# Normalising rows before or inside the transposes: three turns of X in a two-block transformer kernel

### What does this kernel compute?

```python
def rms_norm(x, g):
    xf = x.astype(jnp.float32)
    y = xf * lax.rsqrt(jnp.mean(xf * xf, axis=-1, keepdims=True) + EPS)
    return (y * g.astype(jnp.float32)).astype(x.dtype)
...
def first_block(...):
    h = rms_norm(x, g_mix)              # turn 0, then products with w_in
    ...
    x = x + y @ w_out
    h = rms_norm(x, g_ffn)              # turn 1, then products with w_pq
    x = x + peer(h, ...)
    return rms_norm(x, g_final)         # turn 2
def second_block(x, c, ...):
    h = x * (1.0 + scale) + shift       # (turn 2) then products with a_in_w
    ...
    x = _layer_norm(ALPHA * x + (1.0 + gate) * y, ln_g, ln_b)   # turn 3, then kv_w
```

### Which lines change?

In turns 0, 1 and 2 the diagonal matrices go. VectorE still takes the reciprocal of the root; then ScalarE (tt = 0) and VectorE (tt = 1) each scale four pieces of 128x512. Turns 0 and 1 write the scaled rows to space that is free there (aa, rr) and turn 2 scales X in place. TensorE transposes after each piece, with an identity. The pieces stand among the evacuations of the turned tiles, at c = 0, 1, 4 and 8. The spare products between the pieces stay those of turn 3 alone. Behind turn 2, a later multiplication of X by a row leaves out the scale that X now has.

```diff
+        def turn_source(n):
+            if n >= 2:
+                return X
+            return (aa, rr)[n][:, :, :, :].rearrange("p d c s -> p d (c s)")
+
+        def piece_columns(c):
+            return slice(PIECE_AT[c] * 512, PIECE_AT[c] * 512 + 512)
...
-            def turn(n, by=None):
+            def turn(n):
                 for c in range(KC):
                     if c >= 8:
                         pe.wait_ge(xt_lo_done, KC * n + c - 7)
-                    if n == 3 and c % 4 == 0:
-                        spare_products(8 if c else 28, c % 8, st_hi[:, 0, :])
-                        pe.wait_ge(sem("x_normed"), c // 4 + 1)
-                        pe.wait_ge(sem("x_normed_too"), c // 4 + 1)
+                    if c % 4 == 0:
+                        if n == 3:
+                            spare_products(8 if c else 28, c % 8, st_hi[:, 0, :])
+                        pe.wait_ge(sem("x_normed"), 4 * n + c // 4 + 1)
+                        pe.wait_ge(sem("x_normed_too"), 4 * n + c // 4 + 1)
                     for tt in range(TT):
-                        o, x = PS[:, c % 8, tt * P:tt * P + P], X[:, tt, c * P:c * P + P]
-                        if by:
-                            last = pe.matmul(o, x, by(tt), start=True, stop=True)
-                        else:
-                            last = pe.transpose(o, x, ident)
+                        last = pe.transpose(PS[:, c % 8, tt * P:tt * P + P],
+                                            turn_source(n)[:, tt, c * P:c * P + P], ident)
                     last.then_inc(xt_turned, 1)
...
-            pe.wait_ge(sem("diag_done"), 1)
-            turn(0, lambda tt: diag[:, tt, :])
+            turn(0)
...
# scalar engine, called before the evacuation of each tile c
+            def rows_normed(n, c):
+                if c == 0:
+                    act.wait_ge(sem("rows_scale"), n + 1)
+                if c in PIECE_AT:
+                    act.activation(turn_source(n)[:, 0, piece_columns(c)], X[:, 0, piece_columns(c)], ACT.Identity,
+                                   scale=stat[:, 12:13]).then_inc(sem("x_normed"), 1)
...
# vector engine, called before the low part of each tile c
+            def rows_scale(n):
+                dve.wait_ge(sem("rms_root"), n)
+                link(dve.reciprocal(stat[:, 12:14], stat[:, 2:4]))
+                dve.sem_inc(sem("rows_scale"), 1)
+
+            def rows_normed(n, c):
+                if c in PIECE_AT:
+                    dve.tensor_scalar(turn_source(n)[:, 1, piece_columns(c)], X[:, 1, piece_columns(c)], stat[:, 13:14],
+                                      None, ALU.mult).then_inc(sem("x_normed_too"), 1)
...
-            row_norms(1)
+            rows_scale(1)
             def first_low(c):
+                rows_normed(0, c)
                 if c % 4 == 3:
                     low(0, c // 4)
...
             def last_low(c):
+                rows_normed(1, c)
                 if c == 8:
                     low(f + 7, 3)
...
             def last_down_work(c):
+                rows_normed(2, c)
                 if c == 8:
                     low(FIRST_BODY["xbc"], 3)
...
-                dve.scalar_tensor_tensor(X[:, tt, :], X[:, tt, :], rstd3[:, tt:tt + 1],
-                                         row[:, :], ALU.mult, ALU.mult).then_inc(sem("x3_done"), 1)
+                dve.tensor_tensor(X[:, tt, :], X[:, tt, :], row[:, :], ALU.mult).then_inc(sem("x3_done"), 1)
```

More of the change, by code:

```diff
@@ L809, in _ @@
             spare_products(22, 7)
-            pe.wait_ge(sem("diag_done"), 2)
+            pe.wait_ge(sem("diag_done"), 1)
             for c in range(LC):
@@ L832, in _ @@
             pe.wait_ge(sem("x1_done"), 1)
-            pe.wait_ge(sem("diag_done"), 3)
-            turn(1, lambda tt: diag[:, tt, :])
+            turn(1)
             turned_blocks("w_pq", act_free, ACT_BLOCKS["w_pq"], 1)
@@ L997, in _ @@
             spare_products(28, 4)
-            pe.wait_ge(sem("diag_done"), 4)
-            turn(2, lambda tt: diag[:, tt, :])
+            turn(2)
             def step_and_modulation():
@@ L1498, in _ @@
             high(f + 7, 3)
-            turned(1, lambda c: pc[:, PC["g_ffn"] + c:PC["g_ffn"] + c + 1])
+            turned(1, lambda c: pc[:, PC["g_ffn"] + c:PC["g_ffn"] + c + 1], ahead=lambda c: rows_normed(1, c))
             bodies("w_pq", lambda i, b: act.activation(
@@ L1596, in _ @@
             act.wait_ge(sem("gain_done"), 1)
-            balanced(2, gain, mod[:, 0:KC])
+            balanced(2, gain, mod[:, 0:KC], lambda c: rows_normed(2, c))
             act.sem_inc(sem("conv_read"), 2)
@@ L2095, in _ @@
             dve.tensor_tensor(stat[:, 0:2], stat[:, 0:2], stat[:, 14:16], ALU.add).then_inc(sem("sums_added"), 1)
-            row_norms(3)
+            rows_scale(3)
             def last_low(c):
+                rows_normed(1, c)
                 if c == 8:
@@ L2363, in _ @@
                 .then_inc(sem("gain_done"), 1)
-            row_norms(4)
-            link(dve.tensor_copy(rstd3, stat[:, 12:14]))
+            rows_scale(4)
             dve.wait_ge(sem("gain_done"), 1)
             def last_down_work(c):
+                rows_normed(2, c)
                 if c == 8:
@@ L2629, in rows_applied @@
                 dve.wait_ge(sem("rows_loaded"), 48)
-                dve.wait_ge(sem("x_normed"), 4)
-                dve.wait_ge(sem("x_normed_too"), 4)
+                dve.wait_ge(sem("x_normed"), 16)
+                dve.wait_ge(sem("x_normed_too"), 16)
                 link(dve.tensor_tensor(X[:, tt, :], X[:, tt, :], a_rows[:, 0, :], ALU.mult))
```

### What did one profiled run look like?

One profiled execution on the slowest core, in us unless ns is written; L12 is line 12 of the kernel. 1 busy time (PEld: TensorE's weight loads), 2 busy tenths in 40 slices (PEclk: granted clock), 3 DMA queues, 4 the chain that ended last, 5 costly groups with the idle time before them and its releaser, 6 DMA issues.

```text
span 3259.1 us, 64800 instructions
## 1 busy us (share of the span) xinstructions
PE 3208.9 (98%) x22152; PEld 2946.2 (90%) x22152; DVE 2372.4 (73%) x3842; ACT 1578.0 (48%) x2226; POOL 650.9 (20%) x635
## 2 busy tenths in 40 slices
PE   9999999999999999999999999999999999999997
PEld 8888999999889998899878889999998879988996
DVE  6665468499778997799999775434898877555556
ACT  4755444433454344433444556545766444344443
POOL 1050038200111001100000115886221111100000
PEclk9999999999999999999999999999999999999999
DMA  6435556666787678866655884666776877766444
GB/s 214 146 104 163 173 164 182 190 214 214 247 264 224 214 221 260 264 202 210 202 177 180 263 262 144 185 188 197 241 235 193 290 263 233 247 200 187 149 136 155
DMA packets 185940, 667.86 MB, mean 205 GB/s; under 512 B 24193, under 2 KB 24417, under 8 KB 184529
## 3 DMA queue, kind: packets, MB, share of 16 engines
q1 hardware_dynamic: 149984, 545.91, 54.0%
q0 software_dynamic: 35824, 120.19, 11.9%
HBM read 663.83 MB, written 2.18 MB: 204 GB/s over the span
## 4 chain that ended last, share of the span: by engine, by line
PE 91%; DVE 5%; ACT 2%; issue 1%; DMA 0%; DVEq 0%; ACTq 0%; SPq 0%
PE PS L564 16%; PE PS L566 16%; PE PS L565 16%; PE PS L924 7%; PE PS L928 7%; PE PS L926 7%; PE PS L642 2%; PE PS L641 2%; PE PS L643 2%; PE PS L1106 2%; PE PS L1108 2%; PE PS L1110 2%; PE PS L879 1%; DVE w_lo L1797 1%; PE PS L801 1%
## 5 line engine op out<-in xcount | busy, mean ns | idle before, releaser
L1281 ACT ACTIVATE w_hi<-raw 128x1024 fp32r<-128x1024 f32 x1032 | 1093.0, 1060 | 1500.8 <-PE PS L566 847.0
L1797 DVE TENSOR_TENSOR w_lo<-raw,w_hi 128x1024 fp32r<-128x1024 f32 x872 | 1065.5, 1224 | 563.1 <-ACT w_hi L1281 556.9
L564 PE MATMUL PS<-xt_hi,w_hi 128*128 128x256 f32 x4608 | 1324.8, 287 | 6.0 <-DVEq L1929 2.1
L565 PE MATMUL PS<-xt_lo,w_hi 128*128 128x256 f32 x4608 | 1305.8, 283 | 0.0
L566 PE MATMUL PS<-xt_hi,w_lo 128*128 128x256 f32 x4608 | 1305.4, 283 | 0.0
L564 PEld LDWEIGHTS PS<-xt_hi,w_hi 128*128 128x128 f32 x4608 | 885.7, 192 | 15.9 <-issue 12.9
L565 PEld LDWEIGHTS PS<-xt_lo,w_hi 128*128 128x128 f32 x4608 | 886.3, 192 | 0.4
L566 PEld LDWEIGHTS PS<-xt_hi,w_lo 128*128 128x128 f32 x4608 | 885.8, 192 | 0.0
L475 POOL TENSOR_TENSOR w_lo<-raw,w_hi 128x1024 fp32r<-128x1024 f32 x160 | 393.3, 2470 | 361.2 <-ACT w_hi L1281 234.9
L924 PE MATMUL PS<-w_hi,st_hi 128*128 128x512 f32 x1024 | 401.9, 393 | 0.3
L928 PE MATMUL PS<-w_lo,st_hi 128*128 128x512 f32 x1024 | 398.8, 389 | 0.0
(11 more groups left out here) (404 smaller groups left out, 3483.8 us busy)
## 6 DMA issues: line engine op xcount, KB each, us to landing
raw<-in_u_emb SPq DMA_DIRECT2D x256, 512.0 KB, 3.8
raw<-in_v_emb SPq DMA_DIRECT2D x256, 512.0 KB, 4.5
ada<-in_ada_w POOLq DMA_DIRECT2D x240, 256.0 KB, 4.5
raw<-in_xbc SPq DMA_DIRECT2D x96, 512.0 KB, 3.7
raw<-in_z SPq DMA_DIRECT2D x80, 512.0 KB, 3.7
raw<-in_q SPq DMA_DIRECT2D x64, 512.0 KB, 3.6
raw<-in_a_out SPq DMA_DIRECT2D x64, 512.0 KB, 4.5
raw<-in_k SPq DMA_DIRECT2D x48, 512.0 KB, 4.4
```

Of the source, the lines that this page charges most:

```text
L564: pe.matmul(o, w_h, x_h, start=start, stop=False, skip_group_check=True)
L565: pe.matmul(o, w_h, x_l, start=False, stop=False, skip_group_check=True)
L1281: act.activation(w_hi[:, u, :], raw[:, u, :], ACT.Copy).then_inc(hi_done, 1)
L1797: dve.tensor_tensor(w_lo[:, u, :], raw[:, u, :], w_hi[:, u, :].bitcast(F32), ALU.subtract)\
```

### How fast was the old version?

| | before |
|---|---|
| median of 3 executions | 3260.49 us (3260.39 to 3261.94) |
| the profiled execution's own time, its span | 3260.77 us, 3259.1 us |
| PE busy, PEld busy | 3208.9 us (98%), 2946.2 us (90%) |
| DVE busy, ACT busy | 2372.4 us (73%), 1578.0 us (48%) |
| the chain that ended last, by engine | PE 91%, DVE 5%, ACT 2% |
| L661, products with diag in turns 0 to 2 | 192 instructions, 275 ns median |
| L663, transposes in turn 3 | 32 instructions, 273 ns median |
| L1797, w_lo, the low part of a weight tile, on DVE | 872 instructions, 1224 ns mean |

### What was expected?

Outside the turns TensorE was taken to bound the kernel, so the start of the weight products behind each turn counts. The terms 1.8 + 1.2 + 1.9 + 2.6 = 7.5 us gave 3268.0 us, range 3264.0 to 3271.5 us.

### What happened to the run time?

The kernel needs nearly the same time, 0.20% more.

The changed kernel takes 3267.72 us (median; 3264.99 to 3271.05) against 3260.39 us for the kernel before, taken beside it (3255.24 to 3263.71). The ratio is 1.0020 with an interval of 1.0013 to 1.0026, so the change costs 7.3 us, with an interval of about 4.2 to 8.5 us. The profiled execution took 3265.39 us, with a span of 3263.7 us, 2.3 us under the median.

What follows compares the result with a forecast made beforehand.

Steps and rivals of the forecast that it cites:

- weight products that begin later: Behind turns 0, 1 and 2: scaling pieces on ScalarE and VectorE delay the first weight products, 1.8 + 1.2 + 1.9 us.
- Turns 1 and 2: First weight products late by 1.2 us in turn 1 (pieces among evacuations) and 0.7 + 1.2 = 1.9 us in turn 2.
- the low part of tile 8: xt_lo of tile 8, said to release the weight products; all four pieces of both engines run before it.
- Turn 0: First weight products late by 1.8 us, as weight tiles crowd ScalarE too.
- The clock behind the turns: Behind turns 0 and 1 the clock falls as behind turn 2 (0.72 over 6 us): up to 3.4 us, counted 2.6.
- The other side: Pieces hide in ScalarE's and VectorE's waits, each turn some 3 us shorter, 3251 us; faster by over 0.2%: chance 0.06.
- three engines full: Turns 0 and 1 before: three engines called full, TensorE 7.49 of 8.20 and 7.52 of 8.00 us, ScalarE 7.42 and 7.37.
- the 0.81 and 0.55 of turn 3: Assumed piece times in us: four of 0.81 on ScalarE and four of 0.55 on VectorE per turn.
- TensorE idle over half of each turn: In the changed turns TensorE, with 32 instructions instead of 64 and no spare products between pieces, idles over half.

### Why was the prediction right, and where its terms were off?

The forecast was 3268.0 us, slower: 4.9 us for weight products that begin later and 2.6 us for TensorE's clock. Measured were 3267.72 us against 3260.39, 7.3 us. The loss has two causes. The first is that in each turn four pieces on ScalarE and four on VectorE stand in the same instruction order as the evacuations that release the weight products. The second is that TensorE, with half its instructions and with waits between the pieces, loses its clock. From the scales to the first product the three turns took 9.07, 7.97 and 10.74 us before and 11.72, 8.99 and 12.52 us after, 5.45 us more. With the pieces left out these waits fell to 8.24, 6.22 and 9.98 us, so the pieces cost 8.8 us of delay, of which the halved work of TensorE and the diagonal matrices left out give 3.3 back.

By the times the two causes are of about the same size. Against the kernel before, the change cost 7.3 us; with the pieces left out 2.8; with spare products for TensorE between the pieces 2.6; and with the pieces left out and every square transposed twice, so that TensorE stayed busy, the kernel was 2.3 us faster. The pieces thus cost 4.5 to 4.9 us and the idle TensorE 4.7 to 5.1. Each of these sums is uncertain by 3 us or more, but the executions without pieces (3261.96 to 3264.78 us) overlap neither those of the changed kernel (3264.99 to 3271.05) nor those with every square transposed twice (3256.24 to 3259.38).

- **Turns 1 and 2 were sized well.** Forecast were 1.2 and 1.9 us, measured 1.02 and 1.78. For turn 1 the prediction gave a spacing of evacuations (0.41 us, estimated; the changed trace has 0.36 to 0.40) but no sum that leads to 1.2, so how it was reached cannot be checked. The figure for turn 2 came from turn 3, which already worked in pieces: its wait of 11.2 us from scales to product, with the one conversion of a weight tile (1.22 us) that turn 2 has on top. The changed trace has that conversion where it was put, between VectorE's last piece and the low part of tile 8.
- **Turn 0 was sized too small.** Forecast were 1.8 us, measured 2.65. The prediction took the low part of tile 8 as what releases the products; in turn 1 it does. In turn 0, in TensorE's own order, the eight transposes of tiles 12 to 15 stand ahead of the products, and they waited for VectorE's last piece, which stood behind the low part of tile 7 and a weight conversion. At half clock they then took 1.6 us. With the last two pieces put earlier in turn 0 alone, the wait shortened by 1.07 us; with spare products that kept the clock up, by 0.77 us.
- **The clock behind the turns was sized too large.** The prediction counted 2.6 us for products of turns 0 and 1 at a low clock. The trace shows 0.96 us behind turn 0, none behind turn 1, where the low clock fell among the transposes, and 0.42 us less than before behind turn 2: 0.54 us in all. In this execution most of the low clock lay inside the turns: 0.60 over the 10.5 us of turn 0. Where it falls varies: with the change in turn 0 alone it was 0.84 in the turn and 0.71 behind it, a loss of 1.74 us, which is what the prediction had put at a turn.
- **The sum.** Late products and clock make 5.45 + 0.54 = 6.0 us, where 4.9 + 2.6 = 7.5 were forecast. Both lie inside the measured interval of about 4.2 to 8.5 us. That the forecast came within 0.3 us of the median is in part luck: the late products were put 0.55 us too low and the clock behind the turns 2.1 us too high, and 1.3 us of the 7.3 are found in no turn. The change in turn 0 alone cost 3.8 us (1.3 to 7.2), by the median half of the whole.
- **The other side fell.** It held that the pieces would hide and TensorE's saved half would shorten each turn by some 3 us. Even with no pieces at all the waits shortened by 0.8, 1.75 and 0.8 us only, since ScalarE and VectorE then set the pace: in turn 0 ScalarE was busy for 7.44 of 7.90 us, and in turn 1 TensorE waited 1.18 us for VectorE's low part before the first product.
- **Smaller misreadings.** The prediction called three engines full in turns 0 and 1 of the kernel before; VectorE was not, with 6.08 of 8.20 us and 6.59 of 8.00. A piece took 0.72 us on ScalarE and 0.48 on VectorE, not the 0.81 and 0.55 of turn 3. It had TensorE idle over half of each turn; that held in turn 2 alone (busy 5.17 of 11.00 us), since in turns 0 and 1 the transposes ran at a low clock and took longer.

By the times the clock has a larger part than in the prediction, though the stretches behind the turns show a smaller one. With spare products between the pieces the time fell from 3267.72 to 3263.14 us. With the pieces left out, transposing every square twice instead of once, which is pure waste, made the kernel faster: 3258.34 against 3263.35 us. TensorE's double work in the kernel before thus served as spare products: in turns 0 and 1 the clock was 1.00. The Trainium skill, in Perfetto Trace Analysis, section Transposes, advises that a logical transpose use the transpose operation and not a standard matmul. In these traces that halved TensorE's instructions, from 64 to 32 a turn; here, where evacuations set the pace, that saving was worth less than the clock that it lost.

Three things stay open. The run without pieces came out 2.8 us slower (-0.3 to +5.5), while its turns account for -0.9 us; its trace shows further stretches at a low clock outside the turns (0.72 over 6 us near 1023 us, where the first profile of the kernel before had 1.00, a loss of 1.7 us), and stretches of that kind also differ between two executions of the kernel before, so they cannot be put down to the change. Of the 4.6 us that the spare products gave back, the turns explain 3.0. And the shorter multiplication behind turn 2 was not tested by itself: from turn 2's first product to turn 3's scales the five traces with it took 706.6 to 712.7 us and the three without it 707.7 to 712.2, so it shows no effect beyond this spread.

### What carries over to other kernels?

When work moves from one engine to others, count it in the instruction order of the engines that release the next stage, up to the instruction that releases it, and look also at what the waiting engine itself has to do first in its own order. Work that an engine saves in a stage where it is not the last to finish is worth little here, and on TensorE it can cost: with every square transposed twice the kernel without pieces was 5 us faster than with single transposes. A stage of the same kernel that already works in the new way is a good ruler for the change: its wait, plus the one instruction by which the stages differ, gave 1.9 us where 1.78 was measured.

### What did the runs show of the hardware that had not been expected?

Two executions of the kernel before had spans of 3259.1 and 3262.0 us with turns that agreed within 0.01 us; they differed in where TensorE's clock was low. Behind the same wait of 2.1 us near 45 us the granted clock was 1.00 over 6 us in one and 0.72 in the other, a difference of 1.7 us; behind the same pause of 2.9 us near 2490 us it was the other way, 0.72 in the first and 1.00 in the second. Of the 2.9 us between the spans, 2.7 arose between the first product behind turn 0 and 245 us. The clock also fell among short waits: with the pieces left out, TensorE waited 0.79, 1.09 and 0.77 us among the transposes of turn 0, and the granted clock was 0.81 in the turn and 0.68 over the 6 us behind it. The Trainium skill, in TensorE: Matmul & The Clock Gate, section What's actually happening, states that the timing of the gate that sets this clock runs on freely and does not start anew with a kernel; the two traces fit that, though no run here tests it. Differences of one or two microseconds between two traces are therefore to be read stage by stage, not from the spans.
